# Block 1 without meetings around its recurrence: GELU beside the last set, first powers beside the projections, gate products in pieces

## The diff under test

The two meetings around the scan phase go. In their place: the transposes of C stand between the fourth and the fifth branch tile; the areas of the working buffer are ordered anew, so that the first powers do not overlap what the input phase still uses; ScalarE and GpSimd wait for the branch's stores. TensorE's gate product of a set is cut in pieces: 2 ahead of the transposes, 3 ahead of the state products, 11 behind them. In the last set ScalarE loads seven of the eight Y tiles once H is done (they belong to the first seven sets), runs SiLU and three GELUs, and only then copies the last Y; GpSimd loads the eighth tile after its stores. The GLU and output products wait slice by slice in place of for all.

```diff
--- before.py
+++ after.py
@@ -148,7 +148,7 @@
     return c.ring[:, b % RING, 0:kt * P].rearrange("p (k n) -> p k n", n=P)[:, :, 0:cols]
 
 
-def product_ct(c, pe, g, blocks, acts, ready=None):
+def product_ct(c, pe, g, blocks, acts, ready=None, on=None):
 
     out = start_group(c, pe, g)
     n, total = 0, sum(kt for _, kt, _ in blocks)
@@ -156,7 +156,7 @@
         block_ready(c, pe, b)
         for k in range(kt):
             if ready is not None:
-                pe.wait_ge(c.normed, ready + n + 1)
+                pe.wait_ge(c.normed if on is None else on, ready + n + 1)
             for half in range(HALVES):
                 last = pe.matmul(out[0:cols, half * BANK:(half + 1) * BANK], slot(c, b, kt, cols)[:, k, :],
                                  acts[n][:, half * BANK:(half + 1) * BANK], start=(n == 0), stop=(n == total - 1))
@@ -553,11 +553,11 @@
 
     g0 = c.plan.groups
     b0 = len(c.plan.blocks)
+    gm = [g0 + m + (1 if m >= 4 else 0) for m in range(KT)]
+    gp = c.s5_c_group = g0 + 4
     for m in range(KT):
-        c.plan.add_blocks(columns(c, t["s5_w_in"][0], P * m, 1), g0 + m)
-    c.plan.groups += KT
-    gp = c.plan.groups
-    c.plan.groups += 1
+        c.plan.add_blocks(columns(c, t["s5_w_in"][0], P * m, 1), gm[m])
+    c.plan.groups += KT + 1
     s = c.s5
     raw = c.W[:, 0:2 * 512].rearrange("p (c j h) -> p c j h", c=2, h=S5_H)
     craw = c.W[:, 1024:1024 + 2 * 512].rearrange("p (c q n) -> p c q n", c=2, n=P)
@@ -593,13 +593,14 @@
         pe.transpose(c.pb[0:S5_H, 0, P:P + S5_G], rows_in[0:S5_G, P + 2:P + 2 + S5_H], c.ident[0:S5_G, 0:S5_G])\
           .then_inc(c.rows_turned, 1)
         for m in range(KT):
-            product_ct(c, pe, g0 + m, [(b0 + m, KT, P)], [c.B[:, k, :] for k in range(KT)], normed if m == 0 else None)
-        out = start_group(c, pe, gp)
-        pe.wait_ge(c.s5_c_loaded, 16 * 16)
-        for n in range(2):
-            for q in range(4):
-                last = pe.transpose(out[:, (4 * n + q) * P:(4 * n + q + 1) * P], craw[:, n, q, :], c.ident[:, :])
-        last.then_inc(c.group_done, 1)
+            if m == 4:
+                out = start_group(c, pe, gp)
+                pe.wait_ge(c.s5_c_loaded, 16 * 16)
+                for n in range(2):
+                    for q in range(4):
+                        last = pe.transpose(out[:, (4 * n + q) * P:(4 * n + q + 1) * P], craw[:, n, q, :], c.ident[:, :])
+                last.then_inc(c.group_done, 1)
+            product_ct(c, pe, gm[m], [(b0 + m, KT, P)], [c.B[:, k, :] for k in range(KT)], normed if m == 0 else None)
 
     def scalar(act):
         act.wait_ge(c.s5_rows_ready, 2)
@@ -611,19 +612,20 @@
         act.activation(w[:, 6, :], w[:, 4, :], ACT.Sin).then_inc(c.s5_act, 1)
         act.activation(w[:, 7, :], w[:, 4, :], ACT.Sin, scale=0.5).then_inc(c.s5_act, 1)
         for m in range(KT):
+            if m == 4:
+                got = take_group(c, act, gp)
+                act.activation(s.CT[:, 0].rearrange("p j h -> p (j h)"), got[:, 0:BANK], ACT.Copy)
+                act.activation(s.CT[:, 1].rearrange("p j h -> p (j h)"), got[:, BANK:], ACT.Copy, scale=-1.0)\
+                   .then_inc(c.group_read[gp % 2], 1)
             if m >= 4:
                 act.wait_ge(c.branch_stored[m % 4], 16)
-            got = take_group(c, act, g0 + m).rearrange("p (n s) -> p n s", s=S5_T)
+            got = take_group(c, act, gm[m]).rearrange("p (n s) -> p n s", s=S5_T)
             act.activation(stage[:, m % 4, :].rearrange("p (s n) -> p n s", s=S5_T), got, ACT.Copy)\
-               .then_inc(c.group_read[(g0 + m) % 2], 1)
-        got = take_group(c, act, gp)
-        act.activation(s.CT[:, 0].rearrange("p j h -> p (j h)"), got[:, 0:BANK], ACT.Copy)
-        act.activation(s.CT[:, 1].rearrange("p j h -> p (j h)"), got[:, BANK:], ACT.Copy, scale=-1.0)\
-           .then_inc(c.group_read[gp % 2], 1)
+               .then_inc(c.group_read[gm[m] % 2], 1)
 
     def gpsimd(pool):
         for m in range(KT):
-            taken(c, pool, g0 + m)
+            taken(c, pool, gm[m])
             pool.dma_start(c.branch_dram[m * P:(m + 1) * P, :], stage[:, m % 4, :]).then_inc(c.branch_stored[m % 4], 16)
         for k in range(4):
             pool.wait_ge(c.branch_stored[k], 32)
@@ -771,14 +773,16 @@
         return a.rearrange(f"p ({' '.join(names)}) -> p {' '.join(names)}", **dict(zip(names[1:], shape[1:])))
 
     Pm = area(2, JC, S5_T, S5_H)
+    T = area(2, JC, S5_N)
+    Q = [area(2, JC, S5_T + 1, S5_H)]
+    r8 = area(JC, S5_N)
     into = area(2, JC, P)
-    Q = [area(2, JC, S5_T + 1, S5_H) for _ in range(2)]
+    Hh = area(2, JC, S5_N)
+    KK = area(GC, S5_T * S5_H)
+    U = [area(GC, S5_N)]
     within = area(GC, S5_T * S5_H)
-    KK = area(GC, S5_T * S5_H)
-    r8 = area(JC, S5_N)
-    U = [area(GC, S5_N) for _ in range(2)]
-    T = area(2, JC, S5_N)
-    Hh = area(2, JC, S5_N)
+    U.append(area(GC, S5_N))
+    Q.append(area(2, JC, S5_T + 1, S5_H))
     H = area(2, JC, S5_N)
     Y = area(GC, S5_N)
     T2 = Pm.rearrange("p c j s h -> p c j (s h)")
@@ -793,6 +797,7 @@
                            branch[i * GC:(i + 1) * GC, :, s_, :].rearrange("g h n -> h g n")).then_inc(c.s5_u_loaded[i % 2], 16)
 
     def gpsimd(pool):
+        pool.wait_ge(c.s5_pq_done, 1)
         pool.memset(within[:, :, :], 0.0).then_inc(c.pool_step, 1)
         pool.wait_ge(c.pool_step, POOL_FIRST)
         load_branch(pool, 0)
@@ -814,10 +819,31 @@
                 pool.dma_start(y_out[i * GC:(i + 1) * GC, :, s_, :].rearrange("g h n -> h g n"),
                                Y[s_ * S5_H:(s_ + 1) * S5_H, :, :]).then_inc(c.s5_y_stored, 16)
         pool.wait_ge(c.s5_y_stored, 16 * S5_T * S5_C)
+        pool.dma_start(c.D[:, KT - 1, :], c.y_dram[(KT - 1) * P:KT * P, :]).then_inc(c.s5_y_loaded[3], 16)
+
+    def gates(pe):
+        for i in range(S5_C):
+            out = start_group(c, pe, g0 + i)
+            block_ready(c, pe, b0 + i)
+            for k in range(KT):
+                for half in range(HALVES):
+                    last = pe.matmul(out[:, half * BANK:(half + 1) * BANK], slot(c, b0 + i, KT, P)[:, k, :],
+                                     c.B[:, k, half * BANK:(half + 1) * BANK], start=(k == 0), stop=(k == KT - 1))
+                    if k < KT - 1 or half < HALVES - 1:
+                        yield
+            last.then_inc(c.group_done, 1)
+            yield
 
     def tensor(pe):
+        work = gates(pe)
+
+        def advance(n):
+            for _ in range(n):
+                next(work)
+
         for i in range(S5_C):
             q = Q[i % 2]
+            advance(2)
             pe.wait_ge(c.s5_pq_done, i + 1)
             pt = c.pb[:, 2:4, :].rearrange("p a n -> p (a n)")
             if i >= 1:
@@ -839,6 +865,7 @@
                     last = pe.matmul(kk[:, (e * JC + j) * P:(e * JC + j + 1) * P], s.Bbar[rows, n, i * JC + j, :],
                                      q[rows, n, j, 0:S5_T, :], start=(n == 0), stop=(n == 1))
             last.then_inc(c.s5_turned, 1)
+            advance(3)
             pe.wait_ge(c.s5_into_ready, 2 * i + 2)
             pe.wait_ge(c.s5_u_loaded[i % 2], 16 * S5_T * (i // 2 + 1))
             for n in range(2):
@@ -847,7 +874,7 @@
                         last = pe.matmul(X[n][e * S5_P:(e + 1) * S5_P, j, :], into[:, n, j, e * S5_P:(e + 1) * S5_P],
                                          U[i % 2][:, 2 * j + e, :], start=True, stop=True)
             last.then_inc(c.s5_x_done, 1)
-            product_ct(c, pe, g0 + i, [(b0 + i, KT, P)], [c.B[:, k, :] for k in range(KT)])
+            advance(11)
             pe.wait_ge(c.s5_h_done, i + 1)
             pe.wait_ge(c.s5_within_loaded, 16 * S5_T * (i + 1))
             for g in range(GC):
@@ -859,7 +886,14 @@
                     last = pe.matmul(out, q[rows, n, j, 1:S5_T + 1, :].rearrange("p t h -> p (t h)"), H[rows, n, j, :], start=False, stop=(n == 1))
             last.then_inc(c.s5_y_done, 1)
 
+    def gelu(act, m):
+        act.wait_ge(c.s5_y_loaded[min(m // 2, 2) if m < KT - 1 else 3], 16)
+        act.activation(c.B[:, m, :].rearrange("p (n s) -> p s n", s=S5_T),
+                       c.D[:, m, :].rearrange("p (s n) -> p s n", s=S5_T), ACT.Gelu_apprx_tanh).then_inc(c.s5_y_gelu, 1)
+
     def scalar(act):
+        for k in range(4):
+            act.wait_ge(c.branch_stored[k], 32)
         for i in range(S5_C):
             act.wait_ge(c.s5_turned, 2 * i + 1)
             if i >= 1:
@@ -872,12 +906,25 @@
             act.activation(KK[0:S5_H, :, :].rearrange("p (j e) n -> p e j n", e=2),
                            c.pb[0:S5_H, 0:2, :].rearrange("p e (j n) -> p e j n", j=JC), ACT.Copy).then_inc(c.s5_into_ready, 1)
 
+            if i == S5_C - 1:
+                act.wait_ge(c.s5_h_done, S5_C)
+                act.wait_ge(c.s5_y_stored, 16 * S5_T * i)
+                act.wait_ge(c.s5_kk_stored, 16 * S5_C)
+                for n, (lo, hi) in enumerate(((0, 2), (2, 4), (4, KT - 1))):
```

(38 more changed lines are left out.)

## The program it belongs to

```python
proj = h @ s5_w_in[j]
branch, gate = jnp.split(proj, 2, axis=-1)
y = s5_mixer(branch, ...)          # h_t = lam_bar h_(t-1) + b_bar u_t ; Re(C h) + D u
y = jax.nn.gelu(y)
y = y * jax.nn.sigmoid(y @ s5_w_glu[j] + s5_b_glu[j])
out = (y * jax.nn.silu(gate)) @ s5_w_out[j]
x = x + out
```

## Baseline

| what | us |
|---|---|
| median of 3 runs | 4400.33 |
| profiled execution | 4396.4 |
| its span | 4394.7 |
| TensorE busy in the span | 4029.2 (92%) |
| VectorE busy in the span | 1615.3 (37%) |
| last transposes of the input phase start | 173.11 |
| first transposes of the scan phase start | 189.85 |
| one set, state products to state products | 30.74 |
| a gate product, 16 pieces | 14.00 |
| powers of a set on VectorE | 10.3 |
| eight GELUs on ScalarE | 15.07 |

### One profiled run, no edit

One profiled execution on the slowest core, in us unless ns is written; L12 is line 12 of the kernel. 1 busy time (PEld: TensorE's weight loads), 2 busy tenths in 40 slices (PEclk: granted clock), 3 DMA queues, 4 the chain that ended last, 5 costly groups with the idle time before them and its releaser, 6 DMA issues.

```text
span 4394.7 us, 32299 instructions
## 1 busy us (share of the span) xinstructions
PE 4029.2 (92%) x13223; PEld 2058.0 (47%) x13223; DVE 1615.3 (37%) x2310; ACT 864.4 (20%) x970; POOL 427.5 (10%) x496
## 2 busy tenths in 40 slices
PE   5899699999989899987879999999989999989997
PEld 3455343454444576544434444444435554444553
DVE  6466113220223354224131434343444644234333
ACT  2111202100135121235120000000042431221122
POOL 0143000000000122012000222222200000000000
PEclk8999899999979999998989999999999999989998
DMA  4222211211101101110001111111101001003101
GB/s 116 66 66 55 67 35 37 53 33 34 34 11 34 39 21 43 30 58 20 12 28 47 48 39 48 39 48 39 48 24 30 25 17 32 25 12 96 29 10 43
DMA packets 291104, 174.51 MB, mean 40 GB/s; under 512 B 24095, under 2 KB 281998, under 8 KB 290702
## 3 DMA queue, kind: packets, MB, share of 16 engines
q1 hardware_dynamic: 253008, 126.47, 10.4%
q0 software_dynamic: 9856, 23.87, 2.0%
q10 hardware_dynamic: 28094, 22.11, 1.7%
HBM read 159.20 MB, written 13.21 MB: 39 GB/s over the span
## 4 chain that ended last, share of the span: by engine, by line
PE 52%; DVE 2%; ACT 2%; issue 1%; DMA 0%; POOL 0%; ACTq 0%; DVEq 0%
PE products L161 12%; PE products L278 9%; PE others L278 9%; PE products L2555 8%; PE products L2568 3%; PE others L2634 2%; PE products L1764 1%; PE products L179 1%; PE products L405 1%; PE products L1927 1%; PE others L1958 1%; PE products L1773 1%; PE products L3083 1%; PE products L3082 1%; PE others L1190 1%
## 5 line engine op out<-in xcount | busy, mean ns | idle before, releaser
L161 PE MATMUL products<-normed,weights 128*128 128x512 f32 x1664 | 729.9, 600 | 46.7 <-ACT normed L992 36.6
L161 PEld LDWEIGHTS products<-normed,weights 128*128 128x128 f32 x1664 | 318.0, 192 | 445.0 <-issue 436.1
L161 PE MATMUL products<-gate,weights 128*128 128x512 f32 x768 | 333.3, 595 | 5.0 <-DVE gate L1018 2.5
L2555 PE MATMUL products<-normed,weights 128*128 128x512 f32 (+2 forms) x704 | 318.5, 602 | 5.0 <-DVE normed L391 5.0
L161 PE MATMUL products<-residual,weights 128*128 128x512 f32 x672 | 295.5, 598 | 0.9 <-ACT work L1289 0.9
L161 PEld LDWEIGHTS products<-gate,weights 128*128 128x128 f32 x768 | 146.3, 191 | 190.3 <-issue 183.7
L161 PEld LDWEIGHTS products<-residual,weights 128*128 128x128 f32 x672 | 128.7, 192 | 162.1 <-issue 158.3
L2555 PEld LDWEIGHTS products<-normed,weights 128*128 128x128 f32 (+2 forms) x704 | 125.4, 185 | 162.0 <-issue 160.3
L179 PE MATMUL products<-weights,normed 128*128 128x512 f32 x384 | 167.4, 598 | 5.1 <-DVE normed L391 5.0
L278 PE MATMUL products<-gate,s_small 128*128 128x512 f32 x320 | 139.9, 592 | 0.0
L161 PE MATMUL products<-work,weights 128*128 128x512 f32 x288 | 128.7, 601 | 4.9 <-DVEq L3557 4.9
(11 more groups left out here) (539 smaller groups left out, 5706.3 us busy)
## 6 DMA issues: line engine op xcount, KB each, us to landing
weights<-in_w_in_dram SPq DMA_DIRECT2D x83, 512.0 KB, 3.8
weights<-in_w_up_dram SPq DMA_DIRECT2D x32, 512.0 KB, 4.3
weights<-in_w_down_dram SPq DMA_DIRECT2D x32, 512.0 KB, 4.9
weights<-in_sgu_w_in_dram SPq DMA_DIRECT2D x24, 512.0 KB, 3.8
weights<-in_s_w_in_dram SPq DMA_DIRECT2D x16, 512.0 KB, 4.0
weights<-in_w_out_dram SPq DMA_DIRECT2D x24, 256.0 KB, 2.8
work<-in_x_dram ACTq DMA_DIRECT2D x8, 512.0 KB, 10.3
branch_scratch<-work POOLq DMA_DIRECT2D x8, 512.0 KB, 2.9
```

The costliest lines, as they stand in the source:

```text
L161: last = pe.matmul(out[0:cols, half * BANK:(half + 1) * BANK], slot(c, b, kt, cols)[:, k, :], acts[n][:, half * BANK:(half + 1) * BANK], s ...
L2555: last = pe.matmul(out[0:cols, half * BANK:(half + 1) * BANK], slot(c, f.b, kt, cols)[:, kk, :], acts[kk][:, half * BANK:(half + 1) * BANK ...
```

## On the chip

About level: a run takes 0.25% less time than it did.

| | before | after |
|---|---|---|
| median of 9 runs, us | 4400.33 | 4390.70 |
| lowest to highest, us | 4397.29 to 4403.80 | 4380.81 to 4396.22 |
| profiled execution, us | 4396.4 | 4396.2 |

The ratio is 0.9975, 95% interval 0.9965 to 0.9986: 9.6 us faster, where 47 us were forecast. The profiled execution is the slowest of the nine, so its whole span is a poor measure of the gain; the changed stages in it are a good one.

The account below looks back on a forecast made before the run. TensorE was taken to bound the block, idle only where the recurrence starts, between its steps and where its results go through GELU. Gains 8.6 + 3 + 34 + 2.5 = 48, less 1 for slow clock, gave about 4353 us, range 4342 to 4366.

Parts of the forecast that it names:

- Start: Before the scan's first state products: powers run beside the projections, start near 187.7 instead of 196.3, 8.6 us gained.
- Sets: Eight sets of the recurrence: gate pieces fill two waits, smaller new waits remain; 0.4 us a set, 3 us in all.
- End: From the last H to the GLU products: tile loads and GELUs moved earlier, first group near H + 30; gain 34 us.
- Gate: In the gate phase: the 2.5 us wait before the output product goes.
- The slow clock: TensorE's slow clock after idle: 1 us taken off the summed gain.
- The way named for a slower end: After the broken idle, half clock for four of eight GLU groups, 13.7 us more each: 4408 us; chance of slower 0.03.

## Review

### Why the prediction was wrong

The main cause: after the change TensorE waits 1.55 us in each set for H, the result of VectorE's recurrence, just ahead of the thin products that end the set (128 columns each; a piece of the gate product, called dense here, has 512). Its granted clock then falls from 1.00 to 0.50 and stays there for 13.6 to 17 us, though TensorE is busy; a set takes 36.2 us in place of 30.9. Over the scan that is 37.5 us lost, which eats most of the 45.6 us gained around it. With the wait filled by two useless products the same kernel took 4343.3 us instead of 4390.7, and a set 29.2 us, at 1.00 throughout.

- Start, 8.6 us from powers made beside the projections and no meeting. Right: 7.8 us. The reload of the branch was what remained, 5.9 us of wait.
- Sets: two waits of 1.2 and 1.1 us filled, new ones of 1.6 us for H and 0.3 us for the next powers, "net 0.4 us a set, 3 us in all". This is the step that failed. The wait for H was forecast to a tenth (measured 1.55) but priced as 1.6 us of time. It cost its length and then half speed: in one set the last products took 12.8 us instead of 8.4 and the two pieces behind them 3.6 instead of 1.8. Beside the 29.2 us with the wait filled, sets of 35.2 and 36.7 us lose 6 and 7.5 us. The wait for the next powers did not come at all. Three runs with the pieces in other places bear it out: with the product whole 4350.9 us; with 2 pieces ahead of the transposes and 14 behind the state products, where TensorE has work until H is there, 4332.0 us; and the kernel before with 2, 3 and 11 pieces and nothing else of the change 4441.9 us, 40.6 us slower than before.
- End, 34 us from GELUs beside the last set. Measured 35.1 us, near it in part by luck. The last tile's GELU ended 26.9 us after H (forecast 25), and the last stores were waited for 2.05 us, not the 10.8 us of the kernel before, which the later end of the forecast (H + 32) allowed for. The first GLU group was forecast for H + 30 and came at H + 29.0; but the last products of the set ran at half clock and pushed the last Y copy to H + 13.5 (forecast H + 12). In the three kernels where they ran at 1.00 (the wait filled; the product whole; 2, 0 and 14 pieces), the group came at H + 26.1 to H + 27.6. So the forecast counted a few microseconds too many, and the half clock made up for most of them.
- Gate, 2.5 us from waiting slice by slice. Right: 2.7 us.
- The slow clock. The forecast took 1 us off for it, at one place, behind the long idle at the end. The way named for a slower end put it there too, in four of the eight GLU groups (the products by w_glu); over the eight the granted clock was 0.99. (Before, it had lasted some 5 us of the first group, which took 16.5 us instead of 13.7.) It came where the idle was short.

The sum of the three terms other than the sets is 45.6 us. The kernel with the gate product whole again has those three and not the pieces: it is 50 us faster than before, and in its profiled execution the first output product starts 47.1 us earlier. So the change without its pieces would have met the forecast of 47 us, though by another split: nothing from the sets and 37.6 us at the end.

Why could it not be read before? It could in part. In the kernel before each set had two waits of 1.2 and 1.1 us around the transposes. The transposes of one set, and the KK products behind them:

```profile
407.10:409.00 1.90, 1.90 (x10) 1.57 (x12) 0.00 (x0) 0.76 (x1) 1.76 (x4) 0.50 0.42 56
409.00:411.40 2.40, 2.35 (x33) 1.77 (x32) 0.00 (x0) 1.02 (x1) 2.40 (x5) 0.81 0.58 118
```

Eight transposes took 1.94 us, 1.04 at full clock. A wait of 1.2 us behind 8.4 us of thin products already drew the half clock. But it ended among the KK products, within 4 us, and the next dense product was not slowed; that it would last 13.6 to 17 us behind the new wait stood in no row. The Trainium skill, "TensorE: Matmul & The Clock Gate", in its section on psum-queue depth-cycling, tells of a kernel where frequent micro-idles between groups of matmuls make the clock go to and fro between its two levels. The traces here agree: 1.55 us of wait, and 0.50 granted from 244 to 256 us.

What the runs leave open:

- At which length of wait the clock falls in this kernel. With 2, 0 and 14 pieces a wait of 1.12 us left it at 1.00; with the product whole a wait of 1.20 us, right behind the thin products, was followed by 0.50.
- Why the half clock lasts as long as it does. The last products of a set spent 10 us and more at 0.50 and did not end it, and five dense pieces behind a wait of 5.85 us ended it in at most 7.4 us. But thin work as such does not keep it: the KK products and transposes ended it within 4 us in the kernel before, and at the start of its scan, behind 15.7 us of idle, within 5.4 us of nothing else (1.94 and 3.45 us, against 1.04 and 1.93 at full clock). And in the changed kernel it outlasted two dense pieces in the sets of 36.7 us.

### What to carry to other kernels

Price a new wait of TensorE by more than its length. In these runs one of 1.55 us in front of some 8 us of small products cost 6 to 7.5 us beside itself, one of 5.85 us in front of dense products 2 to 3.2 us. When work is cut in pieces to fill gaps, leave the largest share where the other engine's chain is longest, so that TensorE never waits there: 12.1 us of work against a chain of 11.1 us gave 28.2 us a set, 9.5 us of work 36.2. And look at the granted clock of one iteration, not at the mean of the stage: before, it was 0.94 and hid a stretch at 0.50 in each set.

### What was not expected of the hardware

- Work of no use made the kernel faster: two products of 512 columns in each of eight sets, 14 us in all, gave 47 us.
- The clock followed the wait with a delay: TensorE resumed at 239.59 and ran at full clock for almost 3 us before it fell, while it was busy all the time; in the set at 418.60 the delay was 1.3 us.
- A wait of 5.85 us ahead of dense products was followed by less half clock than one of 1.55 us ahead of thin ones: 4.3 us at 0.50 and 3.1 us at 0.72, against 13.6 us and more.
- The last loads of a stage that ends in a meeting came 9 us later than the same loads without it: before, ScalarE issued them at 452.93, 10.8 us after GpSimd had issued its last store; after, the load behind the stores came 2.05 us after the last issue. Which part of the meeting takes that time was not tried.
